# In-chunk state-space product: both directions in one product, the weight formed by ScalarE and VectorE

### What is the reference?

```python
def ssd_chunked(x, a_dt, bm, cm):              # x is already xs * dt
    ...
    a_cs = jnp.cumsum(a, axis=-1)
    lower = jnp.tril(jnp.ones((l, l), dtype=bool))
    seg = a_cs[..., :, None] - a_cs[..., None, :]
    decay_ls = jnp.exp(jnp.where(lower, seg, -jnp.inf))
    cb = jnp.einsum('bclgn,bcsgn->bcgls', cm, bm)
    y_diag = jnp.einsum('bcgrls,bcsgrp->bclgrp', cb[:, :, :, None] * decay_ls, x)
    decay_to_end = jnp.exp(a_cs[..., -1:] - a_cs)
    states = jnp.einsum('bclgn,bcgrl,bclgrp->bcgrpn', bm, decay_to_end, x)
    ...
    y_off = jnp.einsum('bclgn,bcgrpn,bcgrl->bclgrp', cm, prev, jnp.exp(a_cs))
    return (y_diag + y_off).reshape(b, t, SSD_HEADS, p)

# in ssd_branch
    y_fwd = ssd_direction(xs, bm, cm, dt_f, dt_bias_f, a_log_f)
    y_bwd = jnp.flip(ssd_direction(jnp.flip(xs, 1), ..., jnp.flip(dt_b, 1), dt_bias_b, a_log_b), 1)
    y = (y_fwd + y_bwd + d_skip[:, None] * xs).reshape(b, t, BRANCH_WIDTH)
    y = rmsnorm(y * jax.nn.silu(z[..., :BRANCH_WIDTH]), norm_g)
```

### What does the change do?

The in-chunk weight becomes E x (upper x dt_f + lower x dt_b), where upper and lower are the two halves of C B^T. ScalarE writes upper x dt_f (`forward`, twelve operations a pair), VectorE adds lower x dt_b to it (`backward`, twelve operations a pair), and one multiplication with E gives the weight of both directions. TensorE then multiplies it with the plain transposed x, which ScalarE copies out of PSUM (`copy_x`, between its two halves of an eviction); VectorE scales x by two weights instead of four. The in-chunk product has half as many matmuls. In the pairs whose number is even and at least 2 (`out_in`), the next pair's `forward` follows the eviction of z and its `backward` stands after the output tiles, ahead of the wait for y; in the others `forward` follows the SiLU of the next x, and `backward` stands in the next pair, ahead of the multiplication with E; where a group of B and C begins (every fourth pair) `forward` stands in the pair itself. New semaphores order these; some unused ones are no longer taken.

```diff
--- before.py
+++ after.py
@@ -1107,7 +1108,7 @@
             def window(self, r):
 
                 at, r.at = r.at, 0
-                self.ab, self.cs, self.xx = r(2, 2, T), r(2, 2, 4, P), r(4, NT, P)
+                self.ab, self.cs, self.xx = r(2, 2, T), r(2, 2, 4, P), r(3, NT, P)
                 r.at = at
                 mark = r.at
                 self.raw, self.conv = r(2, T + 6), r(2, T + 2)
...
@@ -1381,7 +1382,7 @@
         def ssd_phase(phase, pre, nxt, mixes):
             w_in = ssd_w_in[0]
             ab, cs, xx = pre.ab, pre.cs, pre.xx
-            xw, xdt = xx[:, 0:2, :, :], xx[:, 2:4, :, :]
+            xw, xtok = xx[:, 0:2, :, :], xx[:, 2, :, :]
             raw, conv, bT, acs_tok, tot_tok, wt, cw, dcol, ssum = (
                 pre.raw, pre.conv, pre.bT, pre.acs_tok, pre.tot_tok, pre.wt, pre.cw, pre.dcol, pre.ssum)
             r = Region(phase, 2 * KC * 512 + TAIL)
...
@@ -1490,6 +1492,7 @@
                     nxt.load_mem(sp, i)
                 sp.wait_ge(gated, LAST)
                 sp.wait_ge(x_scaled, PAIRS)
+                sp.wait_ge(dec_both, PAIRS)
                 nxt.load_mem(sp, 3)
                 sp.wait_ge(ab_exp, PAIRS)
                 sp.wait_ge(seg_ready, PAIRS)
...
@@ -1511,6 +1514,25 @@
                     act.activation(btok[:, 0:2, :], A[5][:, 0:NP_].rearrange("p (c l) -> p c l", l=P), ACT.Copy)
                     act.activation(btok[:, 2:6, :], A[4][:, :].rearrange("p (c l) -> p c l", l=P), ACT.Copy)\
                         .then_inc(bt_taken, 1)
+
+                def copy_x(n):
+                    act.wait_ge(x_scaled, n + 1)
+                    for q, (c0, c1) in enumerate(((0, 2), (2, 6))):
+                        i = act.activation(xtok[:, c0:c1, :], A[2 + q][:, 0:(c1 - c0) * P]
+                                           .rearrange("p (c f) -> p c f", f=P), ACT.Copy)
+                    i.then_inc(x_copied, 1)
+
+                def forward(n):
+
+                    if n % 4 == 0:
+                        act.wait_ge(cb_taken, n // 4 + 1)
+                    if n:
+                        act.wait_ge(dec_ready, n)
+                    for ch in range(NT):
+                        for h in range(2):
+                            i = act.activation(dec[:, ch, h, :], cb_u[:, ch, :], ACT.Copy,
+                                               scale=wt[:, 2, n, 2 * ch + h:2 * ch + h + 1])
+                    i.then_inc(dec_forward, 1)
 
                 silu(2, 0, xs[0])
                 take_bt(0)
...
@@ -1540,7 +1562,11 @@
 
                     j = conv_index(n)
                     if n < LAST:
-                        take_raw(j, n + 1)
+                        take_raw(j, n + 1, lambda: copy_x(n))
+                    else:
+                        copy_x(n)
+                    if n % 4 == 0:
+                        forward(n)
                     decay()
                     if n == LAST:
                         act.wait_ge(sq_summed, n)
...
@@ -1564,10 +1590,14 @@
                         if n:
                             act.wait_ge(sq_summed, n)
                         take_spans(act, z, ACT.Silu)
+                    if out_in(n):
+                        forward(n + 1)
                     if group_unit(n):
                         silu(j + 2, g + 21, cT[1 - g % 2])
                     elif n < LAST:
                         silu(j, n + 1, xs[1 - a])
+                    if n < LAST and (n + 1) % 4 and not out_in(n):
+                        forward(n + 1)
 
                     def square():
                         act.activation(z, y, ACT.Square).then_inc(sq_done, 1)
...
@@ -1609,9 +1639,6 @@
 
                 dve.wait_ge(pre.cst[2], 32)
 
-                def both_heads(t):
-                    return t.unsqueeze(2).broadcast_to(shape)
-
                 def low_part(n):
                     dve.wait_ge(hi_ready, n + 1)
                     hi, lo = mix(n)
...
@@ -1621,18 +1648,27 @@
                     else:
                         c.link(i)
 
+                def backward(n):
+                    dve.wait_ge(dec_forward, n + 1)
+                    for ch in range(NT):
+                        for h in range(2):
+                            i = dve.scalar_tensor_tensor(dec[:, ch, h, :], cb_l[:, ch, :],
+                                                         wt[:, 3, n, 2 * ch + h:2 * ch + h + 1], dec[:, ch, h, :],
+                                                         ALU.mult, ALU.add)
+                    i.then_inc(dec_both, 1)
+
                 for n in range(PAIRS):
                     g, a = n // 4, n % 2
                     def scale_x():
                         dve.wait_ge(x_turned, n + 1)
                         for q, (c0, c1) in enumerate(((0, 2), (2, 6))):
                             ch = slice(2 * c0, 2 * c1)
-                            pieces = [P, 4, 2 * (c1 - c0), 64]
+                            pieces = [P, 2, 2 * (c1 - c0), 64]
                             i = dve.tensor_tensor(
-                                xx.rearrange("p k c (h f) -> p k (c h) f", h=2)[:, :, ch, :],
+                                xw.rearrange("p k c (h f) -> p k (c h) f", h=2)[:, :, ch, :],
                                 A[2 + q][:, 0:(c1 - c0) * P].rearrange("p (c f) -> p c f", f=64).unsqueeze(1)
                                 .broadcast_to(pieces),
-                                wt[:, :, n, ch].unsqueeze(3).broadcast_to(pieces), ALU.mult)
+                                wt[:, 0:2, n, ch].unsqueeze(3).broadcast_to(pieces), ALU.mult)
                             if q:
                                 i.then_inc(x_scaled, 1)
                             else:
...
@@ -1680,9 +1716,11 @@
                     if ahead:
                         conv5(j, n + 1, dense, (0,))
 
+                    if n == 0 or not out_in(n - 1):
+                        backward(n)
                     dve.wait_ge(seg_exp, n + 1)
-                    c.add(dve.tensor_tensor(dec, seg, both_heads(cb_u), ALU.mult))
-                    dve.tensor_tensor(seg, seg, both_heads(cb_l), ALU.mult).then_inc(dec_ready, 1)
+                    dve.wait_ge(dec_both, n + 1)
+                    dve.tensor_tensor(seg, seg, dec, ALU.mult).then_inc(dec_ready, 1)
 
                     dve.wait_ge(prev_set, n + 1)
                     f, b = A[2], A[3]
...
@@ -1723,6 +1761,8 @@
                     if group_unit(n):
                         conv5(j + 1, g + 17, dense + 1)
                         conv5(j + 2, g + 21, dense + 2)
+                    if out_in(n):
+                        backward(n + 1)
 
                     dve.wait_ge(y_done, n + 1)
                     if n:
...
@@ -1814,6 +1854,7 @@
                         pe_dense(pe, between=between)
 
                     pe.wait_ge(x_scaled, n + 1)
+                    pe.wait_ge(x_copied, n + 1)
                     pe.wait_ge(bt_taken, g + 1)
                     for d, src in enumerate((F_SRC, B_SRC)):
                         for s in range(4):
...
@@ -1845,10 +1886,9 @@
                     pe.wait_ge(cs_ready, n + 1)
                     for ch in range(NT):
                         carries = [(d, dst.index(ch)) for d, dst in enumerate((F_DST, B_DST)) if ch in dst]
-                        for d, weight in enumerate((dec, seg)):
-                            for h in range(2):
-                                pe.matmul(chunk(A[0:2], ch)[H64[h], :], xdt[:, d, ch, H64[h]], weight[:, ch, h, :],
-                                          start=(d == 0), stop=False)
+                        for h in range(2):
+                            pe.matmul(chunk(A[0:2], ch)[H64[h], :], xtok[:, ch, H64[h]], seg[:, ch, h, :],
+                                      start=True, stop=False)
                         for d, s in carries:
                             for h in range(2):
                                 mm = pe.matmul(chunk(A[0:2], ch)[H64[h], :], prev[:, d, s, H64[h]],
```

More of the change, by code:

```diff
@@ L621, in memory_phase @@
             post_gain_landed, summed, added, post_sums, post_root, post_scaled, x1_stored = (
-                sem(n + x) for x in ("post_gain_landed", "summed", "added", "post_sums", "post_root", "post_scaled",
-                                     "x1_stored"))
-            macc_landed, res_landed = ([sem(f"{n}{x}{i}") for i in range(2)] for x in ("macc_landed", "res_landed"))
+                sem(n + x) if L else None for x in ("post_gain_landed", "summed", "added", "post_sums", "post_root",
+                                                    "post_scaled", "x1_stored"))
+            macc_landed, res_landed = ([sem(f"{n}{x}{i}") for i in range(2)] if L else None
+                                       for x in ("macc_landed", "res_landed"))
             where = InOrder() if L == 0 else ByColumn()
@@ L1401, in ssd_phase @@
              ab_exp, dec_ready, cs_ready, y_done, gated, hi_ready, sq_done, sq_summed, summed, reduced, rooted,
-             expanded) = (
```

(4 more changed lines are left out.)

### What does the profiler show before the change?

How to read it: one execution, slowest core, us unless ns; L and a number is a source line. 1 busy time by engine, 2 the same in 40 slices (tenths; PEclk the granted TensorE clock), 3 DMA queues, 4 the chain that set the end, 5 groups by cost and what they waited for, 6 DMA issues and landing times.

```text
span 2179.9 us, 31431 instructions
## 1 busy us (share of the span) xinstructions
PE 2117.6 (97%) x12922; PEld 1810.1 (83%) x12922; DVE 1088.5 (50%) x1685; ACT 728.7 (33%) x1682; POOL 932.7 (43%) x623
## 2 busy tenths in 40 slices
PE   7999999999999999999999999999999999999997
PEld 6888887788888888887788887888888888888885
DVE  4103333688888888898811323135323423541436
ACT  4123122344353443444322211043424323432343
POOL 4533333242433443333743332645454445554434
PEclk9999999999999999999999999999999999999999
DMA  5221112343322232235441111331132223122213
GB/s 193 87 70 52 50 58 76 122 106 102 103 79 92 87 107 78 78 107 166 144 135 49 49 58 39 95 95 57 57 93 61 63 61 95 41 66 86 66 49 116
DMA packets 206666, 184.72 MB, mean 85 GB/s; under 512 B 23899, under 2 KB 172667, under 8 KB 206523
## 3 DMA queue, kind: packets, MB, share of 16 engines
q1 hardware_dynamic: 206523, 182.72, 27.2%
HBM read 168.71 MB, written 12.21 MB: 83 GB/s over the span
## 4 chain that ended last, share of the span: by engine, by line
PE 49%; DVE 3%; issue 1%; ACT 1%; DMA 0%; POOL 0%; DVEq 0%; POOLq 0%
PE bank L214 24%; PE bank L264 9%; PE bank L567 6%; PE bank L2288 2%; PE bank L2260 2%; PE bank L1000 2%; PE bank L2271 2%; PE bank L1026 1%; DVE acc L915 1%; PE bank L1064 1%; DVE acc L911 1%; DMA R<-macc_dram 0%; DVE acc L905 0%; DVE R L2149 0%; PE bank L2328 0%
## 5 line engine op out<-in xcount | busy, mean ns | idle before, releaser
L188 POOL TENSOR_SCALAR Wh<-Wraw 128x1024 fp32r<-128x1024 f32 x217 | 253.8, 1170 | 1129.1 <-issue 762.6
L214 PE MATMUL bank<-Hh,Wh 128*128 128x512 f32 (+1 forms) x1936 | 664.4, 343 | 6.4 <-ACT R L1201 3.6
L214 PE MATMUL bank<-Hl,Wh 128*128 128x512 f32 (+1 forms) x1936 | 651.6, 337 | 0.0
L214 PE MATMUL bank<-Hh,Wl 128*128 128x512 f32 (+1 forms) x1936 | 650.5, 336 | 0.0
L191 POOL TENSOR_TENSOR Wl<-Wraw,Wh 128x1024 fp32r<-128x1024 f32 x217 | 550.7, 2538 | 18.1
L214 PEld LDWEIGHTS bank<-Hh,Wh 128*128 128x128 f32 x1936 | 367.2, 190 | 54.9 <-issue 14.4
L214 PEld LDWEIGHTS bank<-Hh,Wl 128*128 128x128 f32 x1936 | 366.8, 189 | 39.1
L214 PEld LDWEIGHTS bank<-Hl,Wh 128*128 128x128 f32 x1936 | 367.4, 190 | 36.5 <-issue 1.7
L298 DVE TENSOR_TENSOR acc<-bank,acc 128x512 f32<-128x512 f32 x240 | 164.8, 690 | 168.3 <-PE bank L264 167.5
L264 PE MATMUL bank<-Wh,Mh 128*128 128x512 f32 x528 | 209.3, 396 | 11.2 <-DVE acc L298 11.2
L264 PE MATMUL bank<-Wh,Ml 128*128 128x512 f32 x528 | 206.5, 391 | 0.0
(11 more groups left out here) (237 smaller groups left out, 3062.2 us busy)
## 6 DMA issues: line engine op xcount, KB each, us to landing
Wraw<-in_na_w_in_dram SPq DMA_DIRECT2D x80, 512.0 KB, 3.7
Wraw<-in_ssd_w_in_dram SPq DMA_DIRECT2D x57, 512.0 KB, 4.1
Wraw<-in_w_out_dram SPq DMA_DIRECT2D x48, 512.0 KB, 3.3
R<-acs_dram SPq DMA_DIRECT2D x16, 1536.0 KB, 6.2
Wraw<-in_w_mem_kv_dram SPq DMA_DIRECT2D x32, 512.0 KB, 3.8
R<-gs_dram SPq DMA_DIRECT2D x32, 128.0 KB, 3.5
R<-R SPq DMA_DIRECT2D x32, 128.0 KB, 3.5
macc_dram<-acc SPq DMA_DIRECT2D x1, 3072.0 KB, 9.1
```

The source lines that it names most:

```text
L188: pool.tensor_scalar(Wh[:, s, :], Wraw[:, s, :], 1.0, 1.0, ALU.mult, ALU.mult).then_inc(pool_c, 1)
L214: mm = pe.matmul(DB[h.k % 2][:, 0:t1 - t0], w[:, k, :], x[:, k, t0:t1], start=(k == 0 and i == 0), stop=(k == KC - 1 and i == 2))
```

### How fast was the old version?

| what | us |
|---|---|
| time, median of 3 runs | 2181.26 (2181.12 to 2186.32) |
| the profiled execution, its own time | 2181.59 |
| its span in the profile | 2179.9 |
| PE busy | 2117.6 (97%) |
| PEld busy | 1810.1 (83%) |
| DVE busy | 1088.5 (50%) |
| ACT busy | 728.7 (33%) |
| POOL busy | 932.7 (43%) |

### What was predicted before the run?

TensorE was taken to set the pace in the state-space phase, issuing matmuls almost without a gap. The terms gave 2181 - 22 + 10 + 3 = 2172 us, 8 times in 10 between 2160 and 2186 us.

### Did it help?

The edit cost 0.51% of the run time.

The change made the kernel slower: 2194.97 us (median of 4 runs, 2193.77 to 2196.26) against 2182.64 us (2181.12 to 2186.32) of the kernel before, measured with it, a ratio of 1.0051 with a 95% interval of 1.0039 to 1.0063.

The account below looks back on a forecast made before the run.

Parts of the forecast that it names:

- the shorter product: Output product on TensorE: 24 of 80 issued passes leave, saving 1.4 us a pair, 22 us in 16 pairs.
- late additions: VectorE's twelve additions, 3.5 us, in its idle time before y in seven even pairs: y 1.2 us late, about 10 us.
- a late copy of x: ScalarE's 0.9 us copy between eviction halves just fits; up to 1 us late in three group-opening pairs, 2 to 3 us.
- VectorE's total hardly changes: VectorE gives up one full pass and half the scaling of x, and gets twelve additions, 3.5 us in all.
- bad case: Additions beside GpSimd's splits take 5 us, copy of x 1 us late every pair: 34 us against 22, 2193 us.
- The sum: Whole kernel: 2181 - 22 + 10 + 3 = 2172 us, from product, additions and copy of x.

### Why was the prediction wrong?

The prediction was 2172 us, faster by about 9 us: 22 us saved by the shorter product, 10 us given back by late additions, 3 us by a late copy of x. The kernel took 2194.97 us.

**The main cause.** In seven of 16 pairs the twelve additions on VectorE ran beside a weight split on GpSimd. One addition in twelve was held up for about 2.2 us (2534 ns against a median of 340 ns), so the twelve took 5.64 us instead of 3.23 us. In six of these pairs VectorE came to y 3.17 us after the product's end, and TensorE waited 2.90 us for the next pair's scaled and copied x; in the seventh the late y held up ScalarE's square of it, for which TensorE waited 3.47 us. With that split made to wait for the additions in the six pairs, and everything else as in the change, the kernel took 2169.41 us: 25.6 us less than with the change, and 0.56% (0.39 to 0.72%) less than before. The Trainium skill, in "SBUF — State Buffer", section "Who interferes with whom", says that a VectorE instruction with two SBUF inputs contends with a GpSimd instruction that reads SBUF, and calls the port pair that the two engines share an exclusive lock. The trace agrees in size: the hold-up of about 2.2 us goes with a GpSimd subtraction of 2.36 us, and without the subtraction beside them none of the twelve took over 346 ns.

Not all of the 25.6 us can be put down to the split. In the profiled executions of the two kernels 21.9 us lie between the first pair's product and the last one's, 14.4 us as shorter waits in the six pairs and 7.5 us as a higher clock behind them. Another 4.0 us lie ahead of the first pair, where the two kernels do the same and the clock was lower with the change (0.97 against 1.00 of full speed between 200 and 300 us, 0.93 against 1.00 in the first 50 us).

This table is worked out from the timelines of PE: the time from the end of one pair's output product to the start of the next pair's state matmuls, in us (first half of a dense unit, transposes, second half, and any wait). Pairs are counted from 0, the group of six is given by its median, that of three by its range. The additions that were held up stand ahead of the stretches of pairs 3, 5, 7, 9, 11, 13 and 15.

| kernel | pair 1 | pairs 3, 5, 7, 9, 11, 13 | pairs 4, 8, 12 | pair 14 | pair 15 |
|---|---|---|---|---|---|
| before | 11.67 | 9.05 | 9.03 | 9.34 | 10.39 |
| the change | 16.73 | 12.11 | 9.04 | 10.64 | 17.31 |
| additions moved into their own pair | 16.72 | 9.06 | 10.92 to 11.05 | 15.38 | 10.40 |
| copy of x left out | 14.68 | 10.15 | 9.24 to 9.25 | 10.73 | 17.17 |
| additions left out | 16.63 | 9.06 | 9.04 to 9.13 | 10.67 | 10.40 |
| split behind the additions | 16.58 | 9.70 | 9.03 to 9.41 | 10.90 | 17.35 |

**The account of the change**, from the end of the first pair's product to that of the last: 566.0 us against 552.7 us, 13.3 us more. The 15 products saved 19.7 us (15 x 1.31). The stretches of the table cost 31.7 us: 6 x 3.06 = 18.4, and 6.9, 5.1 and 1.3 in pairs 15, 1 and 14. A slow clock behind the waits cost 7.7 us, and 7.0 us came back elsewhere between states and product; TensorE's waits for VectorE's output tiles, for one, were 5.4 us instead of 8.2 us. That leaves 12.7 us; 0.6 us is not accounted for. The first pair lies outside this account: with the change its states began 4.0 us later in the profiled execution (424.93 against 420.91 us), behind a stretch that the change does not touch, and its product ended 0.5 us later (440.11 against 439.64 us).

**Point by point.**

- *The shorter product saves 1.4 us a pair, 22 us.* Right: 1.31 us a pair (4.59 to 3.28 us), 21 us in 16 pairs.
- *VectorE's total hardly changes.* Right: 1088.5 us before, 1085.7 us after.
- *The additions take 3.5 us and delay y by 1.2 us, 10 us in seven pairs.* This step failed, in size and not in mechanism. Without GpSimd beside them they take 3.23 us, and y is then 0.75 us late. Beside it they took 5.4 to 5.7 us, and y was 3.17 us late. The term of 10 us measured 25.3 us in the stretches behind these seven pairs (18.4 us in six, 6.9 us in pair 15), and 7.7 us more through the clock. In the kernel before, GpSimd's split ran from 748.94 to 752.43 us, inside the idle time of VectorE that the additions were to fill (749.66 to 753.32 us). Convolution steps on VectorE, 1.02 us in the median, took up to 3.05 us in that phase. So the collision could be read there; the prediction put it only into its bad case. That bad case (additions of 5 us, 2193 us) is close to what came, 2194.97 us, though its second half, a copy that is late by itself in every pair, is not: with the additions moved, the copy stood in its place and the six pairs of the table needed 9.06 us. That the number of the bad case came close is in part luck: pairs 1 and 14 and the clock made up for the copies that were not late.
- *The copy of x just fits, and is up to 1 us late in three pairs.* Half right: the three pairs (4, 8, 12) show no delay at all (9.04 us), but behind a late y the copy is the last link. With the copy left out and the product fed with wrongly weighted x, the wait was 0.94 us instead of 2.90 us and the kernel took 2178.45 us.
- *The sum had no term for TensorE's clock.* The wait itself was not its whole price. In three of the six pairs (5, 7, 11) the state matmuls behind the wait took 3.5 to 3.8 us instead of 2.0 us, and in pair 7 the stretch from there to the product 2.7 us more than before. Two windows of the kernel after around pair 7 (busy time of PE, PEld, DVE, ACT, POOL, then the granted clock) show the wait and the clock behind it, half of full speed, 1.2 instead of 2.4 GHz:

```profile
695.00:700.00 5.00, 2.10 (x10) 1.55 (x9) 4.93 (x5) 4.99 (x11) 0.00 (x0) 0.85 0.00 0
700.00:705.00 5.00, 5.00 (x26) 5.00 (x25) 4.60 (x7) 4.48 (x16) 0.00 (x0) 0.50 0.63 214
```

**Place and amount.** Moving the additions into their own pair brought 21.5 us, leaving them out 38.4 us. The medians of these two kernels differ by 16.9 us, the stretch from the first product to the last by 24.3 us in the profiled executions, of which the one with the additions moved took 4.1 us more than its median. There the difference is about 2 us in each of pairs 4, 8 and 12, 10.2 us in pair 14, where the clock fell to 0.50 behind a wait of 3.67 us, 4.8 us in pair 1 and 1.5 us in each of pairs 5 and 9. Ahead of pairs 4, 8, 12 and 14 three convolution steps on VectorE took 7.4 to 7.6 us beside GpSimd's splits with the additions moved, and 3.1 to 3.8 us with them left out: the additions had pushed the convolution into the splits. So the same collision takes part in the price of the amount too. Whether VectorE would have room for the additions in every pair with the splits out of the way is not shown.

**What stays open.** Pair 1 needs 5 us more than before with the change, and about as much with the additions moved or left out; leaving out the copy brings 2 us of it back. The first pair's product had run partly at a lowered clock in the trace of the kernel before (0.80 between 435 and 440 us) and ran at full clock in that of the change, so TensorE came earlier to a silu that waits for VectorE's convolutions. Counted from the start of the first pair's states, those of pair 1 began 30.4 us later before, 31.9 us later with the change and 29.9 us later without the copy. So 1.5 us of the 5 us are a later start, and the rest is TensorE waiting where it came early. How much of the 1.5 us is the copy and how much the clock, 0.59 between 445 and 450 us with the change, was not separated. Nor is it known whether the lower clock ahead of the first pair, 4.0 us in the profiled execution with the change, was there in its other executions.

### What carries over to other kernels?

The additions were put where VectorE had been idle for 3.67 us; they took 3.23 us there with GpSimd idle beside them and 5.64 us with GpSimd at work. So look at both timelines before putting small operations with two SBUF inputs into a gap, and count a whole GpSimd operation (2.4 us here) for the collision. When the gap ends in work that TensorE waits for, holding the GpSimd operation back behind the small ones can be worth more than moving them (25.6 us against 21.5 us here); where they are moved to, look again, as they push what follows them against GpSimd. And when work is added at several links of a chain, price the chain to its end: here the late additions, the copy and the clock behind the wait added up.

### What was not expected of the hardware?

The hold-up falls almost whole on one instruction: of twelve additions of 128 columns, one took 2534 ns, the first 558 ns, and the median was 340 ns. Over the 192 additions the busy time was 68.3 us with the change and 51.8 us with the additions moved; the difference of 16.5 us is 2.4 us on average for each of the seven collisions.

The same wait of 2.90 us ahead of the state matmuls went with a lower clock in pairs 5, 7 and 11 (states in 3.5 to 3.8 us) and not in pairs 3, 9 and 13 (2.0 us), in one and the same execution. With the split behind the additions and waits of about 0.5 us, the states took 2.0 us in all six.
